# First block of a two-layer hybrid encoder: a changed order of weight rounding on ScalarE and of weight low parts on GpSimd

### What does this kernel compute?

```
h = rms_norm(x) * (1 + scale) + shift
z = h @ w_in_even            # split into q, k, v, g_a, u, g_s
q, k = rope(q), rope(k);  o_a = chunked attention(q, k, v)
# state-space branch on u: B u, complex recurrence, C h, gelu, glu
mixed = concat(o_a * silu(g_a), o_s * silu(g_s));  x = x + gate * (mixed @ w_out_even)
```

### Which lines change?

On ACT the roundings of q2 and q3 move from behind the swap of q1 to between the swaps of q0 and q1. On POOL the low parts of q2, q3 and ga0 move ahead of the sums of the state inputs, the low part of ga1 moves to behind these sums and ahead of the imaginary products, and the wait for ga0's split inside the states goes. Nothing is added or dropped otherwise; in blocks 2 to 4 the order stays.

```diff
@@ ACT
-                for i in range(2):
-                    for S, b in streams(blk):
-                        swap(S, b, f"q{i}", 1 + i)
-                for name, i in (("q2", None), ("q3", None), ("ga0", None), ("ga1", 2), ("ga2", 3), ("ga3", None)):
+                for S, b in streams(blk):
+                    swap(S, b, "q0", 1)
+                hi("q2")
+                hi("q3")
+                for S, b in streams(blk):
+                    swap(S, b, "q1", 2)
+                for name, i in (("ga0", None), ("ga1", 2), ("ga2", 3), ("ga3", None)):
                     hi(name)
@@ POOL
-                lo("q0")
-                lo("q1")
+                for name in ("q0", "q1", "q2", "q3", "ga0"):
+                    lo(name)
                 for half in range(2):
...
-                lo("q2")
-                lo("q3")
+                lo("ga1")
                 for S, b in streams(blk):
...
-                    if S.prompt:
-                        lo("ga0")
-                        if blk == 1:
-                            pool.wait_ge(split, SPLIT.index("ga0") + 1)
                     S.wait(pool, b, "im_parts", 1)
...
-                lo("ga1")
                 for i, name in enumerate((None, "ga2", "ga3", None)):
```

### Where does the old version spend its time?

How to read it: one execution, slowest core, us unless ns; L and a number is a source line. 1 busy time by engine, 2 the same in 40 slices (tenths; PEclk the granted TensorE clock), 3 DMA queues, 4 the chain that set the end, 5 groups by cost and what they waited for, 6 DMA issues and landing times.

```text
span 2182.8 us, 27958 instructions
## 1 busy us (share of the span) xinstructions
PE 2053.6 (94%) x11418; PEld 1638.3 (75%) x11434; DVE 801.2 (37%) x1502; ACT 496.6 (23%) x1047; POOL 442.2 (20%) x312
## 2 busy tenths in 40 slices
PE   8887899899999999999999999999999999799986
PEld 2256666688888857788887757888799876699986
DVE  7535272423443551312235543212425162322222
ACT  1232343322221431100121531000211442200010
POOL 0024514455431301001114001010104100100001
PEclk9988999999999999999999999999998999899998
DMA  8886735697778524555466414655474321345432
GB/s 283 309 240 231 263 152 172 242 316 273 259 291 264 188 87 173 193 189 188 175 198 243 173 62 169 233 191 187 156 235 148 127 78 69 125 155 175 176 145 72
DMA packets 86275, 415.00 MB, mean 190 GB/s; under 512 B 12404, under 2 KB 13460, under 8 KB 51892
## 3 DMA queue, kind: packets, MB, share of 16 engines
q1 hardware_dynamic: 79360, 396.37, 51.3%
q10 hardware_dynamic: 6788, 16.84, 2.6%
HBM read 323.51 MB, written 86.33 MB: 188 GB/s over the span
## 4 chain that ended last, share of the span: by engine, by line
PE 87%; DVE 4%; DMA 3%; POOL 2%; issue 2%; ACT 1%; SPq 0%; DVEq 0%; ACTq 0%; POOLq 0%
PE banks L762 17%; PE banks L760 17%; PE banks L761 17%; PE banks L789 16%; PE banks L1004 5%; PE banks L704 3%; PE banks L962 1%; PE banks L943 1%; PE banks L963 1%; PE banks L881 1%; PE banks L839 1%; DMA ring<-in_ada 1%; PE banks L869 1%; PE banks L812 1%; PE banks L822 1%
## 5 line engine op out<-in xcount | busy, mean ns | idle before, releaser
L760 PE MATMUL banks<-hh,pair 128*128 128x512 f32 x1464 | 584.5, 399 | 24.9 <-POOL pair L523 14.5
L762 PE MATMUL banks<-hh,pair 128*128 128x512 f32 x1464 | 584.8, 399 | 0.0
L761 PE MATMUL banks<-hl,pair 128*128 128x512 f32 x1464 | 577.4, 394 | 0.0
L789 PE MATMUL banks<-hh,pair 128*128 128x272 f32 x1952 | 332.9, 292 | 28.9 <-DVE hl L1604 12.7
L760 PEld LDWEIGHTS banks<-hh,pair 128*128 128x128 f32 x1464 | 278.8, 190 | 100.4 <-POOL pair L523 16.6
L761 PEld LDWEIGHTS banks<-hl,pair 128*128 128x128 f32 x1464 | 278.8, 190 | 68.0 <-issue 1.4
L762 PEld LDWEIGHTS banks<-hh,pair 128*128 128x128 f32 x1464 | 278.5, 190 | 61.5
L789 PEld LDWEIGHTS banks<-hh,pair 128*128 128x128 f32 x1952 | 282.4, 193 | 30.4 <-DVE hl L1604 12.8
L789 PE MATMUL banks<-hl,pair 128*128 128x272 f32 x976 | 205.1, 292 | 0.0
L523 POOL TENSOR_TENSOR pair<-ring,pair 128x1024 fp32r<-128x1024 f32 x62 | 152.8, 2467 | 209.2 <-ACT pair L514 209.2
L1339 POOL TENSOR_TENSOR pp_mem<-pp_mem 128x512 f32<-128x512 f32 x48 | 62.1, 1294 | 578.0 <-ACT pp_mem L1104 578.0
(11 more groups left out here) (294 smaller groups left out, 2300.2 us busy)
## 6 DMA issues: line engine op xcount, KB each, us to landing
pair<-parts_scratch SPq DMA_DIRECT2D x198, 1024.0 KB, 4.8
parts_scratch<-pair SPq DMA_DIRECT2D x66, 1024.0 KB, 7.7
ring<-in_dense SPq DMA_DIRECT2D x62, 512.0 KB, 5.2
pair<-ssm_scratch SPq DMA_DIRECT2D x24, 1024.0 KB, 7.5
ring<-in_ada SPq DMA_DIRECT2D x24, 512.0 KB, 4.7
p_H<-in_ada SPq DMA_DIRECT2D x24, 512.0 KB, 4.7
p_x<-in_x SPq DMA_DIRECT2D x4, 2048.0 KB, 24.7
pair<-glu_scratch SPq DMA_DIRECT2D x8, 1024.0 KB, 5.0
```

Source lines behind the costliest of these rows:

```text
L760: pe.matmul(o, ah, bh, start=first, stop=False)
L761: pe.matmul(o, ah, bl, start=False, stop=False)
L762: return pe.matmul(o, al, bh, start=False, stop=last)
L789: mm = pe.matmul(o[n][:, WAT + WCOLS * half:WAT + WCOLS * (half + 1)], x, h[:, k, WCOLS * half:WCOLS * (half + 1)], start=(k == 0 and step ...
```

### What were the times without the change?

| what | value |
|---|---|
| time, median of 3 runs | 2185.78 us (2183.31 to 2186.01) |
| profiled execution, its own time | 2184.55 us |
| its span, first to last instruction | 2182.8 us |
| mean granted TensorE clock | 0.958 |
| PE busy | 2053.6 us (94%) |
| DVE / ACT / POOL busy | 801.2 / 496.6 / 442.2 us |
| HBM traffic over the span | 188 GB/s |

### Did it help?

The edit hardly moved the run time (-0.23%).

| | before | changed |
|---|---|---|
| median of 10 runs each, same chip | 2183.02 us (2178.94 to 2186.01) | 2178.29 us (2175.86 to 2179.73) |
| profiled execution, its span | 2182.8 us | 2175.9 us |
| PE busy | 2053.6 us (94%) | 2048.7 us (94%) |
| mean granted TensorE clock | 0.958 | 0.958 |

The ratio is 0.9977, with a 95% interval of 0.9967 to 0.9987: 5.0 us less (2.8 to 7.2). A second comparison, made later beside other kernels, gave 0.9971 (0.9961 to 0.9981). The forecast was 3.1 us less.

What follows compares the result with a forecast made beforehand. PE, 94% busy, was taken as the bound, with time only in its first-block gaps and half-clock stretches. +0.6 at y's start and -3.7 inside y gave -3.1 us: 2185.78 to 2182.7, own range 2181.0 to 2184.5.

Steps and rivals of the forecast that it cites:

- The swap of q1 held by q3's data: On ACT, the swap queues behind q3's rounding, which waits for its load; swap and state inputs 5.1 us late.
- Low parts of q2, q3 and ga0 ahead of the sums, hidden: On POOL, done in idle time, 5.8 us ahead of the first sum; 13.3 us of PE's waits gone there.
- the slower rival: On POOL, raw ga0 lands late and its low part holds the sums 5.0 us; 2187.7 us in all, chance 0.15.
- First scan: On DVE after the sums, one POOL low part ahead instead of two; 2.2 us come back, net +2.9 at scans' end.
- States and rotation of q0: On POOL and DVE, low parts of ga0 and ga1 leave this stretch; the rotation starts 1.8 us earlier.
- the walk: POOL's and DVE's lists followed alternately through the states; removing ga0's low part there gives back 2.4 us, bounds 0 to 3.32.
- the rival in which DVE's half is the later one: In the states, DVE's real half ends last, so q0's rotation stays put; -1.2 us, 2184.6, within half-lost case, chance 0.23.
- What PE pays for the gap: On PE, ga2 runs at half clock after 12 us idle, taking 8.0 us for 5.63; y begins 0.6 us later.
- the sum: Forecast total at the start of the scores: +0.6 for y's start, -3.7 for its waits, together -3.1 us.
- Waits in y: On PE in y, two waits for a pair vanish as store and loads are issued into quieter memory; 3.7 us.
- The counter-check: Second tally by PE's gaps, 20.7 for 21.8 us, and half-clock work, -2.4 - 1.75 + 2.4; together -2.9 us.
- meet ahead of ga2: On PE, the waits ahead of q2, ga0 and ga1 don't vanish but merge into one gap of about 12 us.

Runs made afterwards that it cites:

- Experiments 2: Only ScalarE's part of the change (roundings of q2 and q3 ahead of the swap of q1), on the kernel before; 1.0018 of the kernel before.
- experiment 3: The changed kernel with SP's 2 MB store to ssm_scratch issued behind the raw loads of q2 and q3; 0.9960 of the kernel before.
- Experiments 1: Only GpSimd's part of the change, ScalarE rounding q2 and q3 behind the swap of q1 as before; 0.9967 of the kernel before.
- experiment 5: GpSimd's part alone, plus SP's 2 MB store issued behind the raw loads of q2 and q3; 0.9954 of the kernel before.
- experiment 4: The changed kernel with ga1's low part put back behind the imaginary half of the states; 0.9996 of the kernel before.
- experiment 7: The changed kernel with ga2 and ga3 rounded ahead of the swap of q2 and their low parts ahead of q0's rotation; 0.9940 of the kernel before.

### Why was the prediction right, and where it was off?

- *The place and the sign.* The time fell, and it fell between the swap of k and the scores. The direct measurement gives 5.0 (2.8 to 7.2), the second 6.3 (4.2 to 8.5), the traces 4.5 and 4.1; 3.1 was forecast, inside the first interval and outside the second. The forecast is low, by something between 1 and 3 us.
- *The swap of q1 held by q3's data:* 5.4 for 5.1. Experiments 2 and 3 show it as the cause, from both sides: it costs 4.6 when it stands alone, and 3.5 come back when the data is early.
- *Low parts of q2, q3 and ga0 ahead of the sums, hidden:* right in the changed kernel (5.8 us to spare, as forecast). Raw ga0 landed 3.5 us after its issue, so the slower rival's slow landing did not occur. Experiments 1 and 5 show that the rival's place is real: there the sums wait behind ga0's low part for 1.7 and 1.9 us.
- *First scan:* 2.29, and the scans end 51.0 us after the swap of k (208.80 + 2.27 less 160.12) for 48.0 before: +2.9, as forecast, but from 4.9 late at the last sum less 2.0, where 5.1 less 2.2 was forecast. So the first scan was not slow for a reason of its own. What meets POOL's low part is now the small addition just ahead of it on DVE. It stands here as in the changed kernel and, with no low part beside it, as in experiment 4:

```profile
204.53 1.95 DVE L1674 TENSOR_TENSOR work<-work,p_first 128x16 f32<-128x16 f32 x1 [2.88 <-POOL p_ut L1375]
```

```profile
206.58 0.20 DVE L1674 TENSOR_TENSOR work<-work,p_first 128x16 f32<-128x16 f32 x1 [2.87 <-POOL p_ut L1375]
```

The addition ends at 206.48, and POOL's low part beside it at 206.43 (204.03 + 2.40). The Trainium skill (SBUF — State Buffer, "SBUF: two separate sides") says that GpSimd and a VectorE operation with two SBUF inputs hold one port pair in turn, for a whole instruction. The traces agree, with 1.95 us beside a low part and 0.20 without. What one low part costs on the chain was put at 2.2 to 2.3; by the time from the last sum to the end of the scans (5.26 with none, 7.01 with one, 8.98 with two) the first costs 1.75 and the second 1.97. In experiment 7, which has two there again, it is 9.30.
- *States and rotation of q0:* the imaginary half of the states ends 64.45 us after the swap of k for 64.02, so of the 2.9 late, 2.5 came back, for 2.4 in the walk. The real half ended 2.2 us ahead of it (215.71 + 6.66 = 222.37), so the rival in which DVE's half is the later one did not occur. The rotation starts 1.9 earlier for 1.8.
- *What PE pays for the gap:* this term was mis-sized. I took q2's 8.03 us for ga2. ga2 and ga3 together took 12.75 us in the first trace (233.48 to 246.23) and 13.2 in the second, for 13.65 in the sum; the granted clock came back sooner than in q2, where it was at 0.50 for about five us from 204.0, for little more than three in ga2 (rows at the end). y started 0.45 and 0.1 us earlier than before, where 0.6 later was forecast. That is 0.7 to 1.1 of the 1.0 to 1.4 us by which the traces and the forecast differ.
- *Waits in y:* 3.7 forecast, 4.0 measured; 3.7 of it are the two waits. SP's issues in the changed kernel, us to landing last: store of ga2 (233.4), third pair (233.9), fourth pair (240.9):

```profile
parts_scratch<-pair SPq DMA_DIRECT2D x1, 1024.0 KB, 4.9
pair<-ssm_scratch SPq DMA_DIRECT2D x1, 1024.0 KB, 7.0
pair<-ssm_scratch SPq DMA_DIRECT2D x1, 1024.0 KB, 6.4
```

The store of ga2 took 16.5 before and the fourth pair 9.2. The fourth pair now lands at 247.3, in the first step of y, and is needed in the fourth.
- *The counter-check* of the forecast came to -2.9 by other terms than the measured ones. It took 1.1 us off PE's idle time, which fell by 0.2 (0.4 in the second trace), and 1.75 off the work at half clock, where PE's busy time fell by 4.3. It left the state inputs at 6.4 us, for 5.2 measured, and charged ga2 2.4, for 1.5. That it nearly met the sum was luck, and no second proof of it.
- What is left between the traces' 4.1 to 4.5 and the medians' 5.0 to 6.3 lies within the intervals, and no row of a later stage shows it.

What I had right and drew no conclusion from: that the gaps "meet ahead of ga2". The reason for that gap was the order of two lists, and experiment 7, with another order, is 7.3 us ahead at the scores.

### What carries over to other kernels?

Before an operation is moved ahead of another in an engine's list, look when its data lands, not only what it costs: 2 us of rounding held a swap for 5.4 us, and alone it lost 4.6 at the end. Where a list of loads is strictly ordered and gated by earlier work, the value of doing a piece early is often in the loads behind it, here the 4.0 us inside y, and not in the piece. And where several waits of the bottleneck engine merge into one, ask what stands in front of that one by necessity and what only by order; here this was worth more than the change itself.

### What did the runs show of the hardware?

The granted clock fell within an idle of 9 and of 12.6 us of PE each time. It came back after nearly 3 us of work in the state inputs below, after little more than 3 in ga2, and after about 5 in the earlier trace rows. A chunk's 24 matmuls took 5.5 to 5.6 us at full clock, and between 7.1 and 8.3 us right after gaps of 7.5 to 14.5 us, with no order by the length of the gap: 8.0 after 7.5 us (q2 before), 7.1 after 12.6 (ga2 changed), 8.3 after 14.5 (ga2 in experiment 5). The price on the path was 1.9 us in a pair of traces. The rows of the clock in the changed kernel (stretch, length, PE busy, granted clock, DMA share, GB/s):

```profile
190.00:192.90 2.90, 0.00 (x0) 0.50 0.68 133
192.97:195.40 2.43, 2.43 (x46) 0.50 1.04 437
195.00:196.00 1.00, 1.00 (x28) 0.59 1.70 680
...
233.50:236.50 3.00, 3.00 (x7) 0.50 0.81 287
236.80:239.00 2.20, 2.20 (x11) 1.00 0.90 292
```

And q2 of the kernel before, which began at 204.00:

```profile
204.00:206.00 2.00, 2.00 (x5) 0.50 0.43 104
206.00:208.00 2.00, 2.00 (x6) 0.50 0.78 207
208.00:210.00 2.00, 2.00 (x8) 0.69 0.92 231
```

In the kernel before and the changed one, the 512 KB loads of q2 and q3, issued behind a 2 MB store and one or two 1 MB stores, took 13.3 to 14.9 us to land; the loads of ga0, issued later into a quiet stretch (DMA share 0.01 and 0.16 over the two us ahead of the issue), took 3.7 and 3.5. With the 2 MB store behind them (experiment 3) the loads of q2 and q3 took 9.6 and 11.0.
